# The first mixture of experts: split fp32r weights and single experts against plain fp32 weights and sorted pairs

## The chip, the cores and the metric

The kernel runs on one core of one Trainium2 chip. The metric is the device time of one execution in microseconds. Three runs of the kernel before took 2359.56 to 2362.71, with a median of 2362.55. The first mixture of experts is named "first mixture" below, the one of the second block "second mixture".

## The reference

Two transformer blocks on 256 tokens of width 1024. Block one puts 16 meta tokens in front (272 in all), runs a gated recurrence and a dense SwiGLU, then gated linear attention and the first mixture: 8 experts, each token goes to the best two.

```python
logits = (hf @ router).astype(jnp.float32)
top_logit, top_idx = lax.top_k(logits, TOP_K)
top_w = jax.nn.softmax(top_logit, axis=-1)
...
for e in range(N_EXPERTS):
    y = y + gates[:, e:e + 1] * swiglu(hf, w_in[e], w_out[e])
```

Each expert's `w_in` is 1024 x 7168 (3584 columns of gate, 3584 of up), its `w_out` 3584 x 1024, in fp32: 44 MB an expert, 352 MB for the eight. Only the 256 tokens behind the meta tokens are put out, and the kernel runs this mixture on those alone. Block two is attention of two kinds and the second mixture: 16 experts of width 512 in 4 groups, 101 MB of weights.

The inputs are drawn with seed 0, and several of them are then scaled (`gla_norm_g` and `rg_b_gates` by 8, for instance). The reference's own router, evaluated on these inputs, sends this many of the 256 tokens to each expert of the first mixture:

| expert | 0 | 1 | 2 | 3 | 4 | 5 | 6 | 7 |
|---|---|---|---|---|---|---|---|---|
| tokens | 64 | 59 | 60 | 71 | 72 | 45 | 69 | 72 |

In the second mixture the fullest expert has 45 tokens. With the same draw but without the scaling the first mixture's counts would be 69, 62, 68, 62, 65, 62, 59, 65. Of the 69 tokens of expert 6, the five that are nearest to leaving it lead their third-best expert by 0.003, 0.016, 0.022, 0.035 and 0.039 in the logit; the other tokens nearest to joining it are 0.002, 0.007 and 0.053 away.

## The kernel before

The program is written out by hand for each engine; semaphores order the engines. In the first mixture an expert's tokens are picked out by a matmul with a 0/1 matrix (`sel`), up to 128 of them: a token's column is its rank among the tokens of that expert. The weights come in chunks of 1 MB (128 partitions x 2048 fp32), 42 for an expert: 28 of gate and up (4 row blocks x 512 columns), 14 of down (2 row blocks x 1024 columns). SP issues them into four raw slots (`load_chunks`, L473). For precision each chunk is split into two fp32r numbers: ScalarE copies the high part (`split_hi`, L447), VectorE subtracts to get the low part (`split_lo`, L455), and TensorE makes three products (`mm3`, L422 to L424) with the tokens as the stationary operand, also split (`xh`, `xl`; `ah`, `al`). A chunk is 4 x 3 matmuls over 512 columns. Four activation blocks are transposed at a time (L1427), and the output is put back to its tokens by matmuls with the transposed 0/1 matrix (`scatter`, L1436), which add up in four PSUM banks over all experts; at the end VectorE adds them to `h` (L1709).

The ranks also decide on a second round. `dve_moe_ranks` takes the largest count of the eight and compares it with 128; the result is `flags[:, 0:1]`. Behind the round all engines meet, each loads that flag, and where it isn't zero (`moe_again`, L1719 to L1725) all experts are run once more for the tokens of ranks 128 to 255. Only behind this branch does SP load the weights of the next stage (`w_in` of block two).

The second mixture works in another way. Two experts of 64 tokens at most lie side by side in the array (`pe_pairs`): one takes output partitions 0 to 63, the other 64 to 127, in plain fp32 without a split (L1975 for gate and up, L1999 for down), from a ring of 13 slots (`load_ring`, L1904). A chunk there is one contiguous run of 8 KB in each partition. There a flag for more than 64 tokens leads to three more rounds. Plain fp32 matmuls in 32-column pieces also stand in the first stage of the kernel (`pe_modulation`, L568).

VectorE and POOL work out a relative-position bias beside the first mixture (L1877, L1879), which is needed in block two.

Of the kernel before, what the change touches and what calls it, by code (L numbers as in the profile page):

```python
# [7 lines left out]
F32 = mybir.dt.float32  # L8
# [11 lines left out]
CW = 2048  # L20
NRAW, NSPL = 4, 3
NRING, CAP = 13, 64
LAMBDA_INIT = 0.8 - 0.6 * math.exp(-0.3 * 0)
# [92 lines left out]
class Stream:  # L116


    def __init__(self, raw, hi, lo, pe):
        self.raw, self.hi, self.lo, self.pe = raw, hi, lo, pe  # L120
        self.chunks, self.split, self.index, self.stop = [], [], {}, None
# [13 lines left out]
def build(nc, d, out):  # L135
# [14 lines left out]
    with ExitStack() as own:  # L150
        right = lambda name, shape, dt=F32: own.enter_context(nc.sbuf_tensor(name, shape, dt, side="right"))
        xh = right("xh", [128, 8, T], F32R)
        xl = right("xl", [128, 8, T], F32R)
        raw = right("raw", [128, NRAW, CW])
        whi = right("whi", [128, NSPL, CW], F32R)
        wlo = right("wlo", [128, NSPL, CW], F32R)
    right = lambda name, shape, dt=F32: ctx.enter_context(nc.sbuf_tensor(name, shape, dt, side="right"))
# [85 lines left out]
    def plan_moe(S, key, ne, F, f):  # L243
        for what, e_ in moe_order(ne, F):
            wg, wu, wd = f(e_)
            if what == "u":
                for j in range(F // 512):
                    for nm, w in (("g", wg), ("u", wu)):
                        for kh in range(2):
                            S.add((key, e_, nm, j, kh), 128, CW, by_rows(w[512 * kh:512 * kh + 512], 512 * j, 4, 512))  # L250
            else:
                for j in range(F // 256):
                    S.add((key, e_, "d", j), 128, CW, by_blocks(wd, j, 128))

    f1 = lambda e_: (d["moe_w_in"][0, e_][:, 0:3584], d["moe_w_in"][0, e_][:, 3584:7168], d["moe_w_out"][0, e_])
    f2 = lambda e_: (d["w_gate_2"][0, e_], d["w_up_2"][0, e_], d["w_down_2"][0, e_])
    plan_moe(M, "m1", 8, 3584, f1)
# [21 lines left out]
    R2 = Stream([Sig(sem(f"s_ring{i}_in")) for i in range(NRING)], None, None, pe)  # L279
# [3 lines left out]
    class Again:  # L283


        def __init__(self, key, ne, F, f):
            self.pe, self.act, self.dve = (Sig(sem(f"s_{key}_{n}_done")) for n in ("pe", "act", "dve"))
            self.S = Stream([Sig(sem(f"s_{key}_raw{i}_in")) for i in range(NRAW)], Sig(sem(f"s_{key}_hi")),
                            Sig(sem(f"s_{key}_lo")), self.pe)
            plan_moe(self.S, key, ne, F, f)  # L290
            self.bank = Banks(bank.ps)
# [7 lines left out]
    class Again2(Again):  # L299


        def __init__(self, keys):
            self.pe, self.act, self.dve = (Sig(sem(f"s_m2_{n}_done")) for n in ("pe", "act", "dve"))
            self.S = Stream([Sig(sem(f"s_m2_ring{i}_in")) for i in range(NRING)], None, None, self.pe)
            for key in keys:
                plan_pairs(self.S, key)
            self.bank = Banks(bank.ps)

# [59 lines left out]
    def moe_tiles(F):  # L368
        return dict(hh=ph("hh", [128, 2, 1024], F32R), hl=ph("hl", [128, 2, 1024], F32R),
                    ah=ph("ah", [128, max(F // 128, 8), 128], F32R), al=ph("al", [128, max(F // 128, 8), 128], F32R),  # L370
                    sg=ph("sg", [128, 2, 512]), sel=ph("sel", [128, 2, 2, 128], F32R),
                    selT=ph("selT", [128, 4 if F == 512 else 3, 2, 128], F32R), gs=ph("gs", [128, 4]),
                    yh=ph("yh", [128, 1024], F32R), yl=ph("yl", [128, 1024], F32R),
                    y=ph("y", [128, 2, 1024]), rk=ph("rk", [128, 2, 16]), one=ph("one", [128, 128]), cnt=ph("cnt", [128, 2]))

    w1 = moe_tiles(3584)
    pi = ph("pi", [128, 2], I32)
    rb = ph("rb", [128, 128])
    dl = ph("dl", [128, 30, 4])
    j2 = ph("j2", [128, 2, 2], I32)  # L380
    g2f = ph("g2f", [128, 2, 2])
    yf = w1["y"].rearrange("p t n -> p (t n)")
    rel, stp, pkb = yf[:, 0:384], yf[:, 384:768], yf[:, 768:1024].bitcast(I32)
# [859 lines left out]
    def dve_gla(e, s):  # L1243
# [104 lines left out]
        dve.label(("pre_gla",))  # L1348
        dve_ln_finish(e, "ln2", 2, XTILES)
# [3 lines left out]
    def pool_gla_end(e):  # L1353
        pool_ln(e, 2, (pe, "end_gla"), (act, "end_gla"), (dve, "pre_gla"))


    def moe_shape(ne, F):

        return ne, F // 128, F // 512, (2 if F == 512 else 1), (4 if F == 512 else 3)

    def gather_steps(F):

        return (1, 2, 3, 3, 4) if F == 512 else (5, 6, 7, 8, 9)

    PARTS = [("h", 0), ("l", 0), ("h", 1), ("l", 1)]

    def pe_moe_ranks(e, C, w, ne):
# [4 lines left out]
        e.matmul(p[:, 16:16 + ne], w["one"][:, :], masks[:, 0, 0:ne], start=False, stop=True)  # L1372
        e.matmul(p[:, 32:32 + ne], w["one"][:, :], masks[:, 0, 0:ne], start=True, stop=False)
        e.matmul(p[:, 32:32 + ne], w["one"][:, :], masks[:, 1, 0:ne], start=False, stop=True).then_inc(C.pe.s, C.pe.up(("rank", ne)))
# [9 lines left out]

    def pe_moe(e, C, key, ne, F, w, extra=None):
        ne, nf, nj, nb, ns = moe_shape(ne, F)
        S, bk = C.S, C.bank
        Y = {(t, q): bk.take(e, key, "Y", t, q) for t in range(2) for q in range(2)}
        steps = gather_steps(F)

        def choose_sel(x):
            sel = w["sel"][:, x % 2]
            p = bk.take(e, key, "sel", x)
            e.wait_ge(C.dve.s, C.dve.at(key, "sel", x))
            for t in range(2):
                e.transpose(p[:, 128 * t:128 * t + 128], sel[:, t, :].bitcast(F32), idn)
            for t in range(2):
                ins = e.matmul(p[:, 256:257], sel[:, t, :].bitcast(F32), gates[:, t, x:x + 1], start=t == 0, stop=t == 1)
            ins.then_inc(C.pe.s, C.pe.up((key, "sel", x)))
            bk.give((key, "sel", x), (C.act, key, "gs", x))  # L1400

        def part(x, i):
            hl, q = PARTS[i]
            src, sel = w["hh" if hl == "h" else "hl"], w["sel"][:, x % 2]
            p = bk.take(e, key, "part", x, i)
            for k in range(4):
                for t in range(2):
                    ins = e.matmul(p[:, 128 * k:128 * k + 128], src[:, t, 512 * q + 128 * k:512 * q + 128 * k + 128], sel[:, t, :],  # L1408
                                   start=t == 0, stop=t == 1)
            ins.then_inc(C.pe.s, C.pe.up((key, "part", x, i)))  # L1410
            bk.give((key, "part", x, i), (C.dve if hl == "l" and nb == 2 else C.act, key, "part", x, i))

        def gather(x, step):
            if x >= ne:
                return
            if step == steps[0]:
                choose_sel(x)
            for i in range(4):
# [1518 lines left out]
```

## Time and profile before

| | us |
|---|---|
| median of three runs | 2362.55 |
| the profiled execution | 2359.87 |
| its span | 2358.0 |
| TensorE busy in the span | 2104.1 (89%) |
| VectorE busy | 1467.5 (62%) |
| ScalarE busy | 1167.4 (50%) |
| granted TensorE clock, mean | 0.923 |
| first mixture, first gate matmul to last addition | 796.1 to 1832.0 |

The span is the time from the first to the last instruction that the profile shows. A window names a stretch of it in microseconds from its start. A row of instructions names the line, the engine, the operation and the tiles as out<-in. "PEld" is the weight load of TensorE, "SPq" the queue of SP. A plain fp32 matmul shows as two MATMUL records, an fp32r matmul as one. Windows have the granted TensorE clock as a share of 2.4 GHz, and the bytes that the core's DMA engines moved.

### The profile page before, as it was taken

To read this page: it belongs to the slowest core of one execution; us is meant where nothing else is said; L and a number is where in the kernel's file an instruction comes from. 1 tells how busy PE (TensorE), PEld (TensorE's weight loads), DVE (VectorE), ACT (ScalarE), POOL (GpSimd) and SP (SyncE) were. 2 spreads that over 40 slices of the span, in tenths; PEclk is the share of its full clock that TensorE was granted. 3 is DMA by queue.
4 is the path that set the end of the run, shared out by engine and by line. 5 is a ranking of instruction groups with operands and counts; after the bars stand their busy time and mean duration, and the time that the engine had idled before them with its cause. 6 is when DMAs were issued, how large, how long until landed. Compare 5 with 4: busy or idle time off the path is not lost.

```text
span 2358.0 us, 27547 instructions
## 1 busy us (share of the span) xinstructions
PE 2104.1 (89%) x11221; PEld 1662.7 (71%) x11221; DVE 1467.5 (62%) x1550; ACT 1167.4 (50%) x1234; POOL 693.1 (29%) x298
## 2 busy tenths in 40 slices
PE   7698998996787699999999999999999586769997
PEld 6585998664775677878787878788877485644442
DVE  6454545215445589898989898888887565440112
ACT  5842444113323377767677776767776344121110
POOL 2000000000000299999999999300000100000000
PEclk9898999996897699999999999999999687859998
DMA  5554455326325399999999999999997540329995
GB/s 188 159 173 147 161 178 168 110 82 206 122 91 199 99 319 356 326 365 324 352 332 352 341 346 348 325 369 333 362 348 288 167 156 18 116 86 406 419 420 231
DMA packets 266924, 582.96 MB, mean 247 GB/s; under 512 B 11161, under 2 KB 101930, under 8 KB 254496
## 3 DMA queue, kind: packets, MB, share of 16 engines
q1 hardware_dynamic: 264176, 575.09, 68.9%
q0 software_dynamic: 2608, 5.97, 1.0%
q8 instruction: 93, 1.52, 0.3%
q14 instruction: 47, 0.39, 0.0%
HBM read 579.96 MB, written 1.05 MB: 246 GB/s over the span
## 4 chain that ended last, share of the span: by engine, by line
PE 73%; DVE 9%; ACT 8%; DMA 5%; issue 5%; SPq 0%; POOL 0%; DVEq 0%; ACTq 0%; POOLq 0%
PE ps L422 19%; PE ps L423 18%; PE ps L424 18%; PE ps L1975 5%; ACT whi L447 4%; PE ps L1999 2%; DVE wlo L455 2%; DMA raw<-in_moe_w_in 2%; PE ps L1408 1%; PE ps L1427 1%; DMA raw<-in_gla_w_in 1%; DVE sg L1658 1%; PE ps L480 1%; PE ps L1960 1%; PE ps L1942 1%
## 5 line engine op out<-in xcount | busy, mean ns | idle before, releaser
L455 DVE TENSOR_TENSOR wlo<-raw,whi 128x2048 fp32r<-128x2048 f32 (+3 forms) x433 | 1033.4, 2395 | 451.7 <-ACT whi L447 448.6
L447 ACT ACTIVATE whi<-raw 128x2048 fp32r<-128x2048 f32 (+3 forms) x433 | 822.5, 1902 | 513.7 <-PE ps L424 411.3
L422 PE MATMUL ps<-whi,xh 128*128 128x512 f32 (+3 forms) x1264 | 476.9, 377 | 9.2 <-DVE xl L522 5.5
L423 PE MATMUL ps<-wlo,xh 128*128 128x512 f32 (+3 forms) x1264 | 468.9, 371 | 0.0
L424 PE MATMUL ps<-whi,xl 128*128 128x512 f32 (+3 forms) x1264 | 467.8, 370 | 0.0
L1877 POOL TENSOR_SCALAR y<-y,dl 128x384 f32<-128x384 f32 x120 | 389.5, 3246 | 12.2
L637 POOL DMA_DIRECT2D lnt<-in_ln_gain x4 | 2.2, 552 | 1023.0 <-DVE xl L522 687.6
L422 PEld LDWEIGHTS ps<-whi,xh 128*128 128x128 f32 (+1 forms) x1264 | 239.8, 190 | 52.9 <-DVE xl L522 5.4
L424 PEld LDWEIGHTS ps<-whi,xl 128*128 128x128 f32 (+1 forms) x1264 | 239.4, 189 | 43.5
L423 PEld LDWEIGHTS ps<-wlo,xh 128*128 128x128 f32 (+1 forms) x1264 | 240.1, 190 | 38.7
L1879 POOL TENSOR_TENSOR bias<-bias,y 128x384 f32<-128x384 f32 x120 | 258.3, 2152 | 10.0
L422 PE MATMUL ps<-xh,whi 128*128 128x272 f32 (+1 forms) x712 | 211.2, 297 | 9.5 <-DVE wlo L455 9.5
L424 PE MATMUL ps<-xh,wlo 128*128 128x272 f32 (+1 forms) x712 | 209.6, 294 | 0.0
L423 PE MATMUL ps<-xl,whi 128*128 128x272 f32 (+1 forms) x712 | 209.2, 294 | 0.0
L422 PE MATMUL ps<-whi,ah 128*128 128x512 f32 x448 | 178.4, 398 | 0.0
L423 PE MATMUL ps<-wlo,ah 128*128 128x512 f32 x448 | 177.0, 395 | 0.0
L424 PE MATMUL ps<-whi,al 128*128 128x512 f32 x448 | 176.9, 395 | 0.0
L422 PEld LDWEIGHTS ps<-xh,whi 128*128 128x128 f32 (+1 forms) x712 | 134.8, 189 | 11.0 <-DVE wlo L455 9.8
L423 PEld LDWEIGHTS ps<-xl,whi 128*128 128x128 f32 (+1 forms) x712 | 134.8, 189 | 0.5
L424 PEld LDWEIGHTS ps<-xh,wlo 128*128 128x128 f32 (+1 forms) x712 | 134.2, 188 | 0.5
L2102 DVE TENSOR_TENSOR sg<-sg,ps 128x512 f32<-128x512 f32 x8 | 5.5, 688 | 154.1 <-PE ps L1975 154.1
L422 PEld LDWEIGHTS ps<-whi,ah 128*128 128x128 f32 x448 | 84.0, 187 | 23.2 <-issue 2.5
(501 smaller groups left out, 2630.8 us busy)
## 6 DMA issues: line engine op xcount, KB each, us to landing
raw<-in_moe_w_in SPq DMA_DIRECT2D x224, 1024.0 KB, 6.1
raw<-in_moe_w_out SPq DMA_DIRECT2D x112, 1024.0 KB, 5.8
ring<-in_w_gate SPq DMA_DIRECT2D x29, 1024.0 KB, 11.4
raw<-in_ffn_w_in SPq DMA_DIRECT2D x28, 1024.0 KB, 5.1
ring<-in_w_down SPq DMA_DIRECT2D x26, 1024.0 KB, 10.1
raw<-in_w_ada SPq DMA_DIRECT2D x24, 1024.0 KB, 5.2
ring<-in_w_up SPq DMA_DIRECT2D x20, 1024.0 KB, 9.6
raw<-in_ffn_w_out SPq DMA_DIRECT2D x14, 1024.0 KB, 4.9
```

Of the source, the lines that this page charges most:

```text
L422: e.matmul(o, lh, rh, start=start, stop=False)
L423: e.matmul(o, lh, rl, start=False, stop=False)
L424: return e.matmul(o, ll, rh, start=False, stop=stop)
L447: e.activation(whi[0:rows, s % NSPL, 0:n], raw[0:rows, i % NRAW, 0:n], ACT.Copy).then_inc(S.hi.s, S.hi.up((s,)))
L455: e.tensor_tensor(wlo[0:rows, s % NSPL, 0:n], raw[0:rows, i % NRAW, 0:n], whi[0:rows, s % NSPL, 0:n].bitcast(F32), ALU.subtract).then_inc( ...
L480: ins = e.transpose(p[:, c:c + n], src(t, k), idn[0:n, 0:n])
L1408: ins = e.matmul(p[:, 128 * k:128 * k + 128], src[:, t, 512 * q + 128 * k:512 * q + 128 * k + 128], sel[:, t, :], start=t == 0, stop=t == 1)
L1427: ins = e.transpose(p[:, 128 * i:128 * i + 128], w["sg"][:, n % 2, 128 * i:128 * i + 128], idn)
L1877: e.tensor_scalar(stp[:, :], rel[:, :], float(th), dl[:, i, hh:hh + 1], ALU.is_ge, ALU.mult).then_inc(pool.s, pool.up())
L1879: e.tensor_tensor(bias[:, hh, :], bias[:, hh, :], stp[:, :], ALU.add).then_inc(pool.s, pool.up())
L1975: ins = e.matmul(p[64 * v:64 * v + 64, :], xg[:, kk_, u + 64 * v:u + 64 * v + 64], both[v][:, k, :], start=kk_ == 0, stop=kk_ == 7)
L1999: ins = e.matmul(D[q][64 * v:64 * v + 64, :], w["ah"][:, x % 2, f, 64 * v:64 * v + 64], both[v][:, i, 512 * q:512 * q + 512], start=f == 0 ...
```

## The change

The first mixture is rewritten on the pattern of the second. The experts are numbered by places: expert 0 has place 0, and the others follow by falling number of tokens. Pair x takes the expert of rank x (A) and the one of rank 7 - x (B). A has 96 columns: 64 side by side with B's 64, and 32 more in four pieces of 32 output partitions, each with a quarter of the weight columns. Weights are plain fp32, in a ring of 11 slots, without a split; DMA addresses of all but expert 0 come from a register that SP loads from `perm`. The first 8 chunks of expert 0 are issued ahead of its partner's. Gate and up go in groups of 1024, 1024, 1024 and 512 columns. Output goes to `h` after each pair (`gather_out`). `dve_places` sorts, and sets the flag where an A has more than 96 or a B more than 64 tokens. Where the flag is set, three further rounds follow (`m1b`, `m1c`, `m1d`), each over all experts, for the ranks from 96r in A and 64r in B. The layer norm's gain and shift are applied behind the routing instead of ahead of it.

```diff
+NRING1, NMORE1, CAP_A, CAP_B = 11, 1, 96, 64
+NP1 = 4
+GROUPS = [(0, 1024), (1024, 1024), (2048, 1024), (3072, 512)]
...
+        w_in, w_out = d["moe_w_in"][0], d["moe_w_out"][0]
+
...
+        def chunk(x, u, nm, gi, j):
+            if nm == "d":
+                part = lambda v: w_out[bass.ds(v, 1), 256 * j:256 * j + 256, :].rearrange("e (p k) n -> p (e k) n", p=128)
+                m = 2
             else:
...
+                o, n = GROUPS[gi]
+                o, m = o + (3584 if nm == "u" else 0), 2048 // n
+                part = lambda v: w_in[bass.ds(v, 1), 128 * m * j:128 * m * j + 128 * m, o:o + n].rearrange("e (k p) n -> p (e k) n", p=128)
+            pieces = lambda s, v: [(s.rearrange("p (k n) -> p k n", k=m), part(v))]
...
+        for x in range(NP1):
+            steps = [(nm, gi, j) for gi, (_, n) in enumerate(GROUPS) for nm in "gu" for j in range(n // 256)]
+            steps += [("d", 0, j) for j in range(14)]
+            ahead = 8 if x == 0 else 0
+            for u in range(2):
+                for s in steps[:ahead]:
+                    chunk(x, u, *s)
+            for s in steps[ahead:]:
+                for u in range(2):
+                    chunk(x, u, *s)
...
+    ROUNDS1, ROUNDS2 = ("m1b", "m1c", "m1d"), ("m2b", "m2c", "m2d")
+    again1, again2 = Again("m1", NRING1, plan_first, ROUNDS1), Again("m2", NRING, plan_pairs, ROUNDS2)
...
+    def load_first(e, C, main):
+
+        place = {}
+        for i, ((key, x, _, _, _, u), _, _, pieces, _, _) in enumerate(C.S.chunks):
+            slot, before = SLOTS1[i % NRING1]
+            if i >= NRING1:
+                e.wait_ge(C.pe.s, C.pe.at("ring", C.S.name, i - NRING1))
+            elif main:
+                for sig, *mark in before:
+                    e.wait_ge(sig.s, sig.at(*mark))
+            s = 2 * x + u
+            if s and (key, s) not in place:
+                e.wait_ge(dve.s, dve.at("perm"))
+                v = e.value_load(perm[0:1, s:s + 1], min_val=0, max_val=7)
+                place[key, s] = 0 if Sig.counting else v
+            for dst, src in pieces(slot, place[key, s] if s else 0):
+                e.dma_start(dst, src).then_inc(C.S.raw[i % NRING1].s, C.S.raw[i % NRING1].up((i,), by=16))
+
...
+        e.scalar_tensor_tensor(key, p[:, 32:40], 8.0, io, ALU.mult, ALU.subtract).then_inc(dve.s, dve.up())
...
+        e.tensor_scalar(key[:, 0:1], key[:, 0:1], 4096.0, None, ALU.add).then_inc(dve.s, dve.up())
...
+        e.tensor_tensor(pick[:, :, :], key.unsqueeze(1).to_broadcast([128, 8, 8]), key.unsqueeze(2).to_broadcast([128, 8, 8]),
+                        ALU.is_gt).then_inc(dve.s, dve.up())
+        e.wait_ge(dve.s, dve.n)
+        e.tensor_reduce(rank, pick[:, :, :], AX.X, ALU.add).then_inc(dve.s, dve.up())
...
+        e.tensor_scalar(back, rank, -1.0, 7.0, ALU.mult, ALU.add).then_inc(dve.s, dve.up())
...
+        for u, r in enumerate((rank, back)):
+            e.tensor_tensor(pick[:, :, :].rearrange("p (x u) n -> p x u n", u=2)[:, :, u, :], r.unsqueeze(1).to_broadcast([128, 4, 8]),
+                            io[:, 0:4].unsqueeze(2).to_broadcast([128, 4, 8]), ALU.is_equal).then_inc(dve.s, dve.up())
...
+        pick_out(back.unsqueeze(1), many.unsqueeze(1), 1)
+        e.wait_ge(dve.s, dve.n)
+        over = back.rearrange("p (x u) -> p u x", u=2)
+        for u, n in enumerate((CAP_A, CAP_B)):
+            e.tensor_scalar(over[:, u, :], over[:, u, :], -float(n), None, ALU.add).then_inc(dve.s, dve.up())
+        e.wait_ge(dve.s, dve.n)
+        e.tensor_reduce(w1["cnt"][:, 0:1], back, AX.X, ALU.max).then_inc(dve.s, dve.up())
+        e.wait_ge(dve.s, dve.n)
+        e.tensor_scalar(flags[:, 0:1], w1["cnt"][:, 0:1], 0.0, None, ALU.is_gt).then_inc(dve.s, dve.up(("flag", "m1")))
...
+            for gi, (o, n) in enumerate(GROUPS):
                 for nm in "gu":
-                    p = bk.take(e, key, nm, x, j)
-                    for kh in range(2):
-                        wh, wl = (a.rearrange("p (k n) -> p k n", k=4) for a in weights(e, S, (key, x, nm, j, kh)))
-                        for k in range(4):
-                            kk_ = 4 * kh + k
-                            ins = mm3(e, p[:, :], xh[:, kk_, u:u + 128], xl[:, kk_, u:u + 128], wh[:, k, :], wl[:, k, :], kk_ == 0, kk_ == 7)
-                        ins.then_inc(C.pe.s, C.pe.up(used(S, (key, x, nm, j, kh)), (key, nm, x, j)))
-                        if kh:
-                            bk.give((key, nm, x, j), (C.act, key, "silu", x, j) if nm == "g" else (C.dve, key, "mul", x, j))
+                    ps_ = [bk.take(e, key, nm, x, gi, b) for b in range(n // 512)]
+                    po = bk.take(e, key, nm + "o", x, gi)
+                    for j in range(n // 256):
+                        m = 2048 // n
+                        both = pair_weights(e, C, SLOTS1, (key, x, nm, gi, j), m)
+                        for k in range(m):
+                            kk_ = m * j + k
+                            for b in range(n // 512):
+                                for v in range(2):
+                                    e.matmul(ps_[b][64 * v:64 * v + 64, :], a[:, kk_, 64 * v:64 * v + 64],
+                                             both[v][:, k, 512 * b:512 * b + 512], start=kk_ == 0, stop=kk_ == 7)
+                        for k in range(m):
+                            kk_ = m * j + k
+                            for c in range(4):
+                                ins = e.matmul(po[32 * c:32 * c + 32, 0:n // 4], a[:, kk_, 128:160], quarter(both[0][:, k, :], n, c),
+                                               start=kk_ == 0, stop=kk_ == 7)
+                        ins.then_inc(C.pe.s, C.pe.up(*pair_used(C, (key, x, nm, gi, j)), (key, nm, x, gi)))
...
-                        if before >= 0 and step in (2, 3):
-                            scatter(before, step - 2)
-                        gather(x + 1, step)
-                        if nb == 1 and step % 4 == 1 and step > 1:
-                            turn(x, step // 4 - 1)
+                        if step == 2 and before >= 0:
+                            scatter(before)
+                        if x + 1 < NP1 and step == 10:
+                            choose_sel(x + 1)
+                        if x + 1 < NP1 and 11 <= step < 15:
+                            part(x + 1, step - 11)
...
+            for j in range(14):
...
+                        for v in range(2):
+                            e.matmul(D[q][64 * v:64 * v + 64, :], w["ahm"][:, f, 64 * v:64 * v + 64],
+                                     both[v][:, i, 512 * q:512 * q + 512], start=f == 0, stop=f == 27)
+                for q in range(2):
+                    for i in range(2):
+                        c = 2 * q + i
+                        ins = e.matmul(Do[32 * c:32 * c + 32, :], w["aho"][:, 2 * j + i, :], both[0][:, i, 512 * q:512 * q + 512],
+                                       start=j == 0, stop=j == 13)
...
+    def first_again(e, engine):
+
+        C = again1
+        wait_every(e, main, "round_m1")
+        e.wait_ge(pool.s, pool.at("round_m1"))
+        with e.If(e.value_load(flags[0:1, 0:1], min_val=0, max_val=1) != 0):
             if engine == "sp":
...
+                load_first(e, C, False)
+            for r, key in enumerate(ROUNDS1):
+                if engine == "pe":
+                    pe_first(e, C, key, w1)
+                    C.pe.label(("end",))
+                elif engine == "act":
+                    act_first(e, C, key, w1)
+                    C.act.label(("end",))
+                elif engine == "dve":
+                    if r:
+                        e.wait_ge(C.dve.s, C.dve.n)
+                    dve_first(e, C, key, w1, r + 1)
+                    C.dve.label(("end",))
...
+        act_top2(e, "m1")
+        e.wait_ge(dve.s, dve.at("ln2", "full"))
         act_moe_parts(e, "m1", lambda t: w1["hh"][:, t, :], lambda t: h[:, t, :])
...
         dve_top2_gates(e, "m1", 8)
-        dve_moe_ranks(e, w1, 8, flags[:, 0:1], 128)
-        e.wait_ge(dve.s, dve.n)
+        dve_places(e)
+        dve_ln_finish(e, "ln2", 2, XTILES)
+        e.wait_ge(dve.s, dve.n)
```

In TensorE's order the three products per block of a chunk give way to two shapes of plain matmul. The place is the start of the first mixture, behind the picking of the first tokens; `whi`, `wlo` are the split weights, `xh`, `xl` the split tokens, `ring` a ring slot, `xg` the tokens of a pair in one piece. Before:

```order
L1408 MATMUL ps<-sel,hl 128x128 x8
L422 MATMUL ps<-whi,xh 128x512
L423 MATMUL ps<-wlo,xh 128x512
L424 MATMUL ps<-whi,xl 128x512
L422 MATMUL ps<-whi,xh 128x512
```

After:

```order
L1524 MATMUL ps<-sel,hh 128x160
L1525 MATMUL ps<-sel,hl 128x160
L1583 MATMUL ps<-ring,xg 64x512 x8
L1588 MATMUL ps<-ring,xg 32x256 x8
L1583 MATMUL ps<-ring,xg 64x512 x8
```

Twelve matmuls of 128 output partitions for one chunk have become eight of 64 and eight of 32 for two chunks.

On SP's queue the rows between the last chunks of the attention block and the branch read so before (first and last of the first mixture):

```order
L473 DMA raw<-in_w_ada 128x8x256 x3
L473 DMA raw<-in_moe_w_in 128x4x512 x28
L473 DMA raw<-in_moe_w_out 128x2x1024 x14
...
L1725 TENSOR_LOAD flags
L1725 ISA x2
L1725 COMPARE_AND_BRANCH
```

And after:

```order
L484 DMA raw<-in_w_ada 128x8x256 x3
L1429 DMA ring<-in_moe_w_in 128x2x1024 x8
L1426 TENSOR_LOAD perm
L1426 ISA x2
L1429 ISA
L1429 DMA ring<-in_moe_w_in 128x2x1024
...
L1786 TENSOR_LOAD flags
L1786 ISA x2
L1786 COMPARE_AND_BRANCH
L1429 DMA ring<-in_moe_w_in 128x2x1024 x8
L1426 TENSOR_LOAD perm
```

Eight chunks of expert 0 stand ahead of the first load of `perm`, and behind the branch the chunks of the further rounds begin.

## Rows read from the trace of the kernel before

**Rows 1.** Windows: us, busy of five engines, PEclk, DMA share, GB/s.

```profile
796.00:1832.00 1036.00, 1018.40 (x4586) 820.84 (x4586) 900.56 (x520) 719.94 (x504) 660.61 (x244) 0.99 0.94 334
1000.00:1200.00 200.00, 198.70 (x888) 159.26 (x887) 183.73 (x94) 142.29 (x97) 193.43 (x71) 1.00 0.98 349
748.00:758.00 10.00, 1.93 (x9) 1.97 (x10) 6.45 (x8) 5.61 (x5) 0.00 (x0) 0.50 1.04 388
2160.00:2320.00 160.00, 158.26 (x836) 71.19 (x834) 17.04 (x41) 23.02 (x45) 0.00 (x0) 1.00 1.01 420
```

**Rows 2.** Groups by line, 1000 to 1200 us: busy, mean ns, idle before and its releaser.

```profile
L455 DVE TENSOR_TENSOR wlo<-raw,whi 128x2048 fp32r<-128x2048 f32 x67 | 168.9, 2535 | 16.0 <-ACT whi L447 15.3
L447 ACT ACTIVATE whi<-raw 128x2048 fp32r<-128x2048 f32 x67 | 128.5, 1919 | 47.7 <-PE ps L424 41.5 <-DMA raw<-in_moe_w_out 4.2 <-DMA raw<-in_moe_w_in 2.0
L422 PE MATMUL ps<-whi,xh 128*128 128x512 f32 x154 | 61.6, 400 | 0.0
```

**Rows 3.** Page, DMA issues: count, KB each, us to landing.

```profile
raw<-in_moe_w_in SPq DMA_DIRECT2D x224, 1024.0 KB, 6.1
raw<-in_moe_w_out SPq DMA_DIRECT2D x112, 1024.0 KB, 5.8
```

**Rows 4.** Timeline of TensorE, second mixture: start, us, line, tiles, count.

```profile
2143.56 0.28 PE L1942 MATMUL ps<-sel,hh 128*128 128x128 f32 x1
2143.67 0.28 PE L1943 MATMUL ps<-sel,hl 128*128 128x128 f32 x1
2143.88 0.64 PE L1975 MATMUL ps<-xslot,xg 128*64 128x512 f32 x1
...
2149.39 3.65 PE L1975 MATMUL ps<-ring,xg 128*64 128x512 f32 x16
2152.88 3.60 PE L1999 MATMUL ps<-ring,ah 128*64 128x512 f32 x16
```

**Rows 5.** Timeline of TensorE, 32-column matmuls of the modulation.

```profile
740.41 1.07 PE L568 MATMUL ps<-raw,silp 128*32 128x256 f32 x16
741.41 0.61 PE L556 MATMUL ps<-cst,row 128*128 128x1 f32 x4
```

**Rows 6.** Timeline of TensorE, the transposes of an activation block.

```profile
858.85 0.63 PE L1427 MATMUL ps<-cst,sg 128*128 128x128 f32 x4 [0.19 <-DVE sg L1658]
```

**Rows 7.** Chain of waits into the first mixture: start, us, what.

```profile
767.08 5.09 DMA lnt<-in_ln_bias
772.19 2.37 DVE h L644 x2
774.59 2.37 DVE h L648 x2
777.00 0.04 issue
777.04 1.06 ACT hh L1746
778.13 2.36 DVE hl L1752 x2
...
788.33 6.94 PE ps L1408 x32
...
796.10 0.76 PE ps L422
```

**Rows 8.** Chain of waits out of the first mixture.

```profile
1824.91 0.24 PE ps L424
...
1827.36 2.15 PE ps L1436 x8
1829.51 0.02 issue
1829.53 2.49 DVE h L1709 x4
...
1835.83 10.52 DMA raw<-in_w_in
```

More of the change, by code:

```diff
@@ L1383, in dve_moe_ranks, with wait_every @@
         e.tensor_scalar(flag, w["cnt"][:, 0:1], float(cap), None, ALU.is_gt).then_inc(dve.s, dve.up(("flag", ne)))
[L1385 to L1389, printed above, removed]
+    def wait_every(e, C, mark):
+        for sig in (C.pe, C.act, C.dve):
+            e.wait_ge(sig.s, sig.at(mark))
+    hi_at = lambda key: ring[:, NSPL + M.chunks[M.index[key]][4] % NSPL, :]
@@ new lines, in build, with ring_slots @@
+    lo_at = lambda key: ring[:, M.chunks[M.index[key]][4] % NSPL, :]
+    def ring_slots(nm, last, more, end):
+        split = [i for i in range(last - NRAW, last) if M.chunks[i][4] is not None]
+        out = [(ring[:, 2 * NSPL + i % NRAW, :], ((M.lo, M.chunks[i][4]),)) for i in split]
+        out += [(f((nm, i)), ((pe, "used", M.index[nm, i]),)) for i in (1, 2, 3) for f in (hi_at, lo_at)]
+        out += [(ring[:, 2 * NSPL + i % NRAW, :], ((pe, "used", i),)) for i in range(last - NRAW, last) if i not in split]
+        return out + [(a, ((pe, end), (act, end), (dve, end))) for a in more]
@@ new lines, in build, with load_ring @@
+    SLOTS1 = ring_slots("go", first, [more1[:, i, :] for i in range(NMORE1)], "end_gla")
+    def load_ring(e, C, slots, main):
+        for i, (_, _, _, pieces, _, _) in enumerate(C.S.chunks):
+            slot, before = slots[i % len(slots)]
+            if i >= len(slots):
+                e.wait_ge(C.pe.s, C.pe.at("ring", C.S.name, i - len(slots)))
+            elif main:
+                for sig, *mark in before:
+                    e.wait_ge(sig.s, sig.at(*mark))
+            for dst, src in pieces(slot):
+                e.dma_start(dst, src).then_inc(C.S.raw[i % len(slots)].s, C.S.raw[i % len(slots)].up((i,), by=16))
@@ new lines, in choose_sel, with part @@
+            ins.then_inc(C.pe.s, C.pe.up((key, "sel", x)))
+            bk.give((key, "sel", x), (C.act, key, "selT", x))
+            bk.give((key, "gs", x), (C.act, key, "gs", x))
+        def part(x, i):
+            sel = w["sel"][:, x % 2]
+            p = bk.take(e, key, "part", x, i)
+            for k in range(2):
+                for t in range(2):
+                    o, a = p[:, 160 * k:160 * k + 160], 256 * i + 128 * k
+                    e.matmul(o, w["hh"][:, t, a:a + 128], sel[:, t, 0:160], start=t == 0, stop=False)
+                    ins = e.matmul(o, w["hl"][:, t, a:a + 128], sel[:, t, 0:160], start=False, stop=t == 1)
+            ins.then_inc(C.pe.s, C.pe.up((key, "part", x, i)))
+            bk.give((key, "part", x, i), (C.act, key, "part", x, i))
```

639 lines of the change are left out of this document (270 added, 369 removed).

## The prediction

> **What bounds the kernel now.** I read the windows first. The first mixture takes 796 to 1832 us, 44% of the span, at a TensorE clock of 1.00, with TensorE busy for 199 of 200 us while VectorE has 184 and DMA moves 349 GB/s [rows 1]. The groups tell what the work is: in 200 us 67 chunks are split, at 2.5 us each on VectorE, which waits little (16 us, for ScalarE), and ScalarE in turn waits for the third product [rows 2]. So TensorE, fed by the splits, bounds the stage at about 3 us a chunk: 1036 us / 336 chunks = 3.08. The page's issues show 224 + 112 = 336 chunks of 1 MB, which is each weight once [rows 3]: the second round did not run, as it should not with at most 72 tokens against a limit of 128. The second mixture is what the first is to become: there DMA moves 420 GB/s over 160 us and TensorE has gaps between its weight loads [rows 1].
>
> **The change, part by part.** I do the sum first for one round, and then ask how many rounds there are.
>
> TensorE for a pair of chunks. Eight 64-column matmuls take 3.49 us (2149.39 to 2152.88, 16 records) [rows 4]. Eight 32-column matmuls over 256 columns take 1.00 us (740.41 to 741.41) [rows 5], so the four pieces do run beside each other: one after the other they would take 8 x 0.43 = 3.4 us, half of a side-by-side pair's 0.87 each. Each chunk pair also changes shape twice. Starts 0.11 us apart become 0.21 us where the shape changes [rows 4], so I take 0.1 us a change. The Trainium skill (TensorEngine Tiling, Key Properties) says that changing the tiling mode drains TensorE; by that rule each change would cost what is still in the array, and the trace's 0.1 us agrees with a short drain. By the rule's sense 84 changes a pair of experts speak against this change, and without them a pair would be 8 us shorter.
>
> A pair of experts then costs: 24 chunk pairs of gate and up at 3.49 + 1.00 + 0.2 = 4.69 make 112.6; the last group has sixteen short pieces a chunk pair, 32 records, which I price by their issue at 2.0 us: 4 x 5.69 = 22.8; down has four pieces over 512 columns, streamed like one side-by-side pair, 0.87: 14 x 4.56 = 63.8. Then 35 transposes at 0.63 / 4 = 0.16 [rows 6] make 5.5, picking the next tokens 32 x 0.11 x 160 / 128 = 4.5 [rows 4] plus 2.5 for the 0/1 matrices, 16 scatter matmuls at 2.15 / 8 = 0.27 [rows 8] 4.3, and their changes of shape about 1.5. Sum: 217.5 us, 870 for four pairs.
>
> DMA for the same. 84 chunks for a pair of experts. With runs of 2 KB, as the first mixture's weights have now, a free stretch shows 388 GB/s; with 8 KB, as in the second mixture, 420 [rows 1]. That is 2.70 and 2.50 us a chunk. The change has 48 chunks of 4 KB runs, not in the trace and bounded by these two; I take the middle, 2.60; 8 of 2 KB; 28 of 8 KB. Sum 124.8 + 21.6 + 70.0 = 216.4 us, 866 for the round. The two streams are thus equal, and with equal streams each other's small waits add up; eleven slots hold five chunk pairs, some 25 us, which smooths most of it. I take 222 us a pair, 888 a round. Bounds: 208 (TensorE without shape changes and with 3.42 for eight) and 252 (each chunk at the 349 GB/s of the first mixture now, 3.00 us) [rows 1].
>
> Splits. 336 copies on ScalarE and as many subtractions on VectorE go (128.5 and 168.9 us per 67) [rows 2]. They run beside TensorE, so they save nothing beyond the bound already counted. SP's loads of `perm` and its address arithmetic stand between DMAs with 2.5 us for each; I cost them at nothing, between 0 and 1 us for each of the 8 loads a round.
>
> Start. Now the layer norm's wait for its shift (5.09), its finish (4.74), the split of the tokens (3.4) and the picking (6.94) stand in the chain up to 796.10 [rows 7]. The change puts routing ahead of the finish, so the 5.09 are covered; it adds about 25 small VectorE operations, 24 pieces of 0/1 matrix, and parts of 160 columns instead of 128: 6.94 x 1.25 = 8.7. I put that at 15 us more less 5: the first gate matmul at about 806. Eight chunks of expert 0 have then landed and three of its partner's are due, so the start costs no more. Bounds: 796 to 815.
>
> End. Scaling, scatter and the additions take 7 us behind the last product (1824.91 to 1832.02) [rows 8] and stay. The round ends at 806 + 888 + 7 = 1701, against 1832: 131 us saved.
>
> **The number of rounds.** This decides the time. The limit is no longer 128. `dve_places` adds 4096 to the key of expert 0, so expert 0 takes the first A place whatever its count. With the counts 64, 59, 60, 71, 72, 45, 69, 72 the order is 0, 4, 7, 3, 6, 2, 1, 5. A has 64, 72, 72, 71 tokens, all under 96. B has the last four: 69, 60, 59, 45. Expert 6 with 69 tokens is above 64, the difference is 5, the largest of the eight, and the flag is 1. Sorted without that addition, A would be 72, 72, 71, 69 and B 64, 60, 59, 45, and the flag 0. And the branch behind the flag isn't one round but three, each over all 336 chunks; for the last two all 0/1 matrices are empty, and the work is the same. For the flag to stay 0 five of expert 6's tokens would have to go elsewhere, the fifth of them over a logit distance of 0.039.
>
> The further rounds cost 3 x 888 = 2664, plus the way in: 3.8 us from the last addition to the next DMA issue, as now (1832.02 to 1835.83) [rows 8], and about 15 until the first product; plus 7 at the end. That is 2690. Between the rounds TensorE loses some 15 us for picking, which the 888 hold (870 + 15).
>
> Sum against the profiled execution: 2359.9 - 131 + 2690 = 4919. Its 2359.87 is 2.7 below the median of 2362.55. I predict 4920 us.
>
> **Rivals.**
> - *One round* (the other side). If the flag stays 0, the time is 2359.9 - 131 = 2229 us, faster by 5.6%. It decides at 64 tokens in the fullest B. For it: the unscaled draw would have 69, 68, 65, 65 in A and 62 at most in B, so another set of inputs in the timed run would do. Against it: the inputs as the reference states them.
> - *DMA stays at today's rate.* If the first mixture's 349 GB/s [rows 1] is what these weights can be read at, a round is 1008 us: start 806, end 1821, 11 saved; 3 x 1008 + 26 = 3050; 5399 us. For it: the DMA share is 0.98 at 349 GB/s, so the engines look busy. Against it: the same runs moved at 388 GB/s when TensorE didn't hold them up, with a share of 1.04. The Trainium skill (DMA: Bandwidth & Descriptors, Where 436 GB/s comes from) gives about 358 GB/s as HBM's limit per core. This trace's 420 over 160 us is above that, so I don't use it; by it a round would be an estimated 984 us.
> - *The 32-column pieces don't overlap* inside this pattern: 2.4 us more for most chunk pairs, about 100 a pair of experts, 317 in all, 1268 a round, 6430 us. Rows 5 speak against it.
> - *The rounds are shorter than I think*: 208 us a pair gives 832 a round, end at 1645 (187 saved), 3 x 832 + 26 = 2522: 4695 us.
>
> **How the numbers follow.** Four rounds at 4700 to 5150: 0.77, the likeliest case, with that as its own range. Four rounds with DMA slower, up to 5400: 0.07. Four rounds below 4700: 0.02. Pieces that don't overlap: 0.01. One round: 0.13. The range 4695 to 5400 holds 0.84. A measurement of this kernel can tell 0.2% (5 us) from no change. Slower by more than that: 0.87, in all cases of four rounds. Faster: 0.125, nearly all of the one-round case. Within 0.2%: 0.005, one round with a slow stream that happens to land there.
>
> **What would show it.** DMA issues of the mixture's weights: 4 x 336 = 1344 instead of 336, and 1.4 GB moved for it. Four stretches of like shape, each near 888 us, with DMA at 395 to 410 GB/s. ScalarE and VectorE below a tenth or two in them. Chunk pairs on TensorE 4.6 to 4.8 us apart where it isn't waiting; eight 32-column matmuls near 1 us. First gate matmul at 800 to 815. From the last round on, attention and the second mixture as before, some 525 us. The prediction is wrong if the issues are 336, or if a round is outside 832 to 1008 us.

## The result and the profile after

The changed kernel takes 4868.87 us (median of four runs, 4863.26 to 4871.36) against 2362.63 (median of four runs of the kernel before): 2.060 times as long, 95% interval 2.057 to 2.064. The forecast was 4920 in a range of 4695 to 5400. The profiled execution took 4863.26 us with a span of 4861.5.

The page's DMA issues count how often the weights were read (tiles, queue, count, KB each, us to landing):

```profile
ring<-in_moe_w_in SPq DMA_DIRECT2D x814, 1024.0 KB, 18.2
ring<-in_moe_w_out SPq DMA_DIRECT2D x409, 1024.0 KB, 20.1
more<-in_moe_w_in SPq DMA_DIRECT2D x82, 1024.0 KB, 18.2
more<-in_moe_w_out SPq DMA_DIRECT2D x39, 1024.0 KB, 20.2
```

These are 1344 chunks, four times the 336 of [rows 3]. The page's 40 slices show the same without a count. Behind the first seven, DMA is busy for nine tenths or more in twenty-eight slices, but for four that hold an end or a start of a round, and DVE and ACT show zeros there (under a tenth).

```profile
DVE  5553443000000000000000000000000000025401
ACT  6342321000000000000000000000000000015211
DMA  5554445999999889999998999999899999983297
GB/s 168 157 171 139 127 139 193 410 413 412 411 412 406 340 344 413 407 415 410 413 410 324 413 410 413 407 416 407 324 410 413 412 411 412 405 306 106 87 399 328
```

Cut at the last addition of each round (L1740), the windows of the changed kernel are these; columns as in [rows 1]:

```profile
802.30:1675.30 873.00, 832.03 (x5568) 300.17 (x5568) 48.06 (x96) 54.11 (x119) 311.83 (x243) 0.99 0.98 391
1675.30:2574.60 899.30, 840.25 (x5628) 307.67 (x5628) 51.83 (x121) 55.51 (x124) 0.00 (x0) 0.98 1.00 401
2574.60:3460.40 885.80, 842.01 (x5628) 306.66 (x5628) 51.77 (x120) 55.51 (x124) 0.00 (x0) 0.99 1.00 399
3460.40:4342.70 882.30, 838.60 (x5628) 305.33 (x5628) 51.78 (x120) 55.51 (x124) 0.00 (x0) 0.99 0.98 391
4342.70:4861.50 518.80, 404.79 (x2224) 264.02 (x2224) 184.67 (x455) 138.57 (x288) 7.55 (x12) 0.86 0.60 229
```

The first round ends at 1675.3 us where it ended at 1832.0 [rows 8]: 156.7 us saved. Three more rounds take 899.3 + 885.8 + 882.3 = 2667.4. What follows takes 518.8 instead of 2358.0 - 1832.0 = 526.0. The sum, 2358.0 - 156.7 + 2667.4 - 7.2 = 4861.5, is the span. What is left to explain is why there are four rounds and what sets the length of one.

At the start of the second round the chain of waits (start, us, what) shows how the way in looks, and then the step:

```profile
1674.05 1.30 DVE h L1740 x2
1675.50 0.28 SPq L1786
1675.80 0.16 SPq L1786
1676.18 0.39 SPq L1429
...
1684.38 17.93 DMA ring<-in_moe_w_in
1702.45 6.32 PE ps L1583 x16
1708.77 1.00 PE ps L1588 x16
1709.77 3.58 PE ps L1583 x16
1713.35 1.00 PE ps L1588 x16
```

SP reads the flag and, being told yes, issues the first chunk of another round within 2 us of the last addition. Here the chain goes through the partner's first chunk, the ninth in order, which lands at 1702.3: the way in takes 27.1 us, from the last addition to the first product. In the third and fourth round, whose first chunks are loaded before the round ahead of them has ended, it takes 12.1 and 12.7 us. A chunk pair is then 3.58 + 1.00 = 4.58 us of TensorE, against 4.69 in the forecast.

### The profile page after: what moved, and what is told of

Same layout as the page of the kernel before. It is cut to its first block, busy times and chain, and to the rows that moved or that the text cites. A ratio compares the mean times of both kernels' runs of the same rounds, so it can differ in the third digit from the quotient of the medians.

```text
span 4861.5 us, 67437 instructions
## 1 busy us (share of the span) xinstructions
PE 4435.3 (91%) x29109; PEld 2058.7 (42%) x29109; DVE 776.3 (16%) x1568; ACT 662.1 (14%) x1218; POOL 346.6 (7%) x298
## 3 DMA queue, kind: packets, MB, share of 16 engines
HBM read 1636.93 MB, written 1.05 MB: 337 GB/s over the span
## 4 chain that ended last, share of the span: by engine, by line
PE 58%; DMA 29%; SPq 4%; DVE 4%; ACT 3%; issue 1%; POOL 0%; DVEq 0%; ACTq 0%
PE ps L1583 24%; DMA ring<-in_moe_w_out 17%; DMA ring<-in_moe_w_in 8%; PE ps L1588 7%; SPq L1429 4%; PE ps L433 4%; PE ps L434 4%; PE ps L435 4%; PE ps L1619 4%; PE ps L2007 2%; DMA more<-in_moe_w_in 2%; PE ps L2031 1%; PE ps L1624 1%; PE ps L1558 1%; PE ps L1536 1%
## 5 line engine op out<-in xcount | busy, mean ns | idle before, releaser
L1583 PE MATMUL ps<-ring,xg 128*64 128x512 f32 x6512 | 1648.2, 602 | 81.8 <-DMA ring<-in_moe_w_in 50.9
L1583 PEld LDWEIGHTS ps<-ring,xg 128*64 128x64 f32 x6512 | 494.2, 137 | 910.0 <-issue 865.1
L1619 PE MATMUL ps<-ring,ahm 128*64 128x512 f32 x3272 | 817.7, 597 | 66.6 <-DMA ring<-in_moe_w_out 61.4
L1619 PEld LDWEIGHTS ps<-ring,ahm 128*64 128x64 f32 x3272 | 269.2, 136 | 543.6 <-issue 543.6
L1588 PE MATMUL ps<-ring,xg 128*32 128x256 f32 (+1 forms) x7472 | 441.2, 359 | 0.0
L1588 PEld LDWEIGHTS ps<-ring,xg 128*32 128x32 f32 x7472 | 195.8, 109 | 392.2 <-issue 332.0
L1583 PE MATMUL ps<-more,xg 128*64 128x512 f32 x656 | 298.7, 598 | 6.7 <-DMA ring<-in_moe_w_in 3.6
L466 DVE TENSOR_TENSOR wlo<-raw,whi 128x2048 fp32r<-128x2048 f32 (+6 forms) x97 | 213.7, 2208 | 303.8 <-ACT whi L458 303.7
L1624 PE MATMUL ps<-ring,aho 128*32 128x512 f32 x1632 | 217.3, 605 | 0.0
L1767 DVE SCALAR_TENSOR_TENSOR yl<-ps,gs,yh 128x512 fp32r<-128x512 f32 x32 | 22.6, 746 | 1100.3 <-ACT yh L1705 1100.3
L1940 POOL TENSOR_SCALAR lnt<-lnt,h 128x384 f32<-128x384 f32 x120 | 188.6, 1572 | 12.2
## 6 DMA issues: line engine op xcount, KB each, us to landing
ring<-in_moe_w_in SPq DMA_DIRECT2D x814, 1024.0 KB, 18.2
more<-in_moe_w_in SPq DMA_DIRECT2D x82, 1024.0 KB, 18.2
ring<-in_w_down SPq DMA_DIRECT2D x26, 1024.0 KB, 10.2
```

What stands on the lines that cost most here:

```text
L466: e.tensor_tensor(wlo[0:rows, s % NSPL, 0:n], raw[0:rows, i % NRAW, 0:n], whi[0:rows, s % NSPL, 0:n].bitcast(F32), ALU.subtract).then_inc( ...
L1583: e.matmul(ps_[b][64 * v:64 * v + 64, :], a[:, kk_, 64 * v:64 * v + 64], both[v][:, k, 512 * b:512 * b + 512], start=kk_ == 0, stop=kk_ == 7)
L1588: ins = e.matmul(po[32 * c:32 * c + 32, 0:n // 4], a[:, kk_, 128:160], quarter(both[0][:, k, :], n, c), start=kk_ == 0, stop=kk_ == 7)
L1619: e.matmul(D[q][64 * v:64 * v + 64, :], w["ahm"][:, f, 64 * v:64 * v + 64], both[v][:, i, 512 * q:512 * q + 512], start=f == 0, stop=f == 27)
L1624: ins = e.matmul(Do[32 * c:32 * c + 32, :], w["aho"][:, 2 * j + i, :], both[0][:, i, 512 * q:512 * q + 512], start=j == 0, stop=j == 13)
L1940: e.tensor_scalar(stp[:, :], rel[:, :], float(th), dl[:, i, hh:hh + 1], ALU.is_ge, ALU.mult).then_inc(pool.s, pool.up())
```

## Experiments

Each is the changed kernel but for the edit shown. "Last addition" is the end of the mixture in the trace.

**Sorted by tokens alone.**

```diff
-        e.tensor_scalar(key[:, 0:1], key[:, 0:1], 4096.0, None, ALU.add).then_inc(dve.s, dve.up())
-        e.wait_ge(dve.s, dve.n)
...
-            ahead = 8 if x == 0 else 0
+            ahead = 0
...
-            if s and (key, s) not in place:
+            if (key, s) not in place:
```

> The changed kernel without the addition that puts expert 0 first and without chunks ahead: all places by number of tokens, A 72, 72, 71, 69, B 45, 59, 60, 64. Theory (the flag decides): one round, 336 loads of the mixture's weights, about 4869 - 2667 (the three further rounds of the changed trace) = 2202 us, and less by up to 20 if the start without chunks ahead lets DMA run at full rate from the first step. Rival (the further rounds have another cause, or more than one cause): still near 4869. Rival on the start: SP must wait for the sort at about 780 us before any weight is loaded, and the time is 2202 or more.

Measured: 2189.61 us, 0.928 of before (0.925 to 0.931). The branch is not taken. SP's wait for the sort does no harm that shows: DMA moves 346 GB/s from 790 to 800 and 408 from 800 to 810, and the first product starts at 806.0. That is 3.7 us later than in the changed kernel, but the version with seven slots below, which waits for the sort in the same way, starts at 799.6.

**Another expert first.** The edit above removes two things, the addition and the chunks ahead. This control keeps both, and keeps each engine's instructions in the same order; only the forced expert is one with 72 tokens.

```diff
-        e.tensor_scalar(key[:, 0:1], key[:, 0:1], 4096.0, None, ALU.add).then_inc(dve.s, dve.up())
+        e.tensor_scalar(key[:, 7:8], key[:, 7:8], 4096.0, None, ALU.add).then_inc(dve.s, dve.up())
...
-            for dst, src in pieces(slot, place[key, s] if s else 0):
+            for dst, src in pieces(slot, place[key, s] if s else 7):
```

> The changed kernel with expert 7 (72 tokens) put first in place of expert 0 (64 tokens); chunks ahead kept. The same instructions but for one column and one address. B then has 45, 59, 60, 64. Theory: one round, 2202 us. Rival (something other than the 69 tokens of expert 6 in B sets the flag): near 4869.

Measured: 2201.56 us, 0.933 (0.931 to 0.936). The page now has the weights once (the chunks in the extra slot, 21 and 9, bring them to 336):

```profile
ring<-in_moe_w_in SPq DMA_DIRECT2D x203, 1024.0 KB, 18.2
ring<-in_moe_w_out SPq DMA_DIRECT2D x103, 1024.0 KB, 20.1
```

So the difference of 2667 us hangs on which expert is forced into A. With expert 0 there, 69 tokens are in a B of 64; with expert 7 there, 64 are. The forecast of 2202 us came from the changed kernel's trace by taking the three rounds away, and it was met within 1 us.

**One further round instead of three.**

```diff
-    ROUNDS1, ROUNDS2 = ("m1b", "m1c", "m1d"), ("m2b", "m2c", "m2d")
+    ROUNDS1, ROUNDS2 = ("m1b",), ("m2b", "m2c", "m2d")
```

> The changed kernel with one further round behind the flag in place of three. Theory (each round costs the same whether it has tokens or not): 4869 - 886 - 882 = 3101 us. Rival (empty rounds are cheaper or dearer than the one with 5 tokens): away from 3101 by more than 20.

Measured: 3107.5 us (two runs), 1.317 (1.313 to 1.321), 6.5 above the expectation and inside its 20. That is 4868.87 - 3107.5 = 1761 us for two rounds, 881 each, and both are rounds without a token. The round with the 5 tokens was 899.3 in the changed kernel's trace, and it is the one with the long way in. Counted from its first product to its last addition it took 872.1 us, against 873.0 for the first round and 873.7 and 869.6 for the two empty ones: a round costs the same whether it has tokens or not.

**Chunks ahead only in the first round.**

```diff
-            ahead = 8 if x == 0 else 0
+            ahead = 8 if x == 0 and key == "m1" else 0
```

> The changed kernel with the 8 chunks of expert 0 ahead only in the first round; in the three further rounds each chunk is followed by its partner's. Theory (with chunks ahead the ring frees one slot a step in order, so DMA runs at half its rate for 8 steps, some 16 us a round): 4869 - 3 x 16 = 4820 us. Rival (TensorE's gap between the rounds, 21 us, hides it, or the ring catches up): 4869 within 5.

Measured: 4821.19 us, 2.044 (2.039 to 2.049), 48 us less than the changed kernel, as expected. By the traces the three rounds are 19.4, 14.5 and 12.0 us shorter, so the sum was met but not by three equal parts. In the windows at the start of the third round, first the changed kernel from 2590 us on, then the same stretch here, the ring's part can be seen:

```profile
2590.00:2600.00 10.00, 10.00 (x66) 3.22 (x64) 0.00 (x0) 0.00 (x0) 0.00 (x0) 0.90 0.35 111
2600.00:2610.00 10.00, 10.00 (x70) 3.24 (x68) 0.00 (x0) 1.36 (x3) 0.00 (x0) 1.00 0.67 224
2610.00:2620.00 10.00, 10.00 (x70) 3.10 (x66) 0.00 (x0) 0.00 (x0) 0.00 (x0) 1.00 0.71 251
```

```profile
2570.00:2580.00 10.00, 10.00 (x68) 3.22 (x66) 0.00 (x0) 0.00 (x0) 0.00 (x0) 0.96 0.63 198
2580.00:2590.00 10.00, 10.00 (x72) 3.11 (x72) 0.00 (x0) 1.36 (x3) 0.00 (x0) 1.00 0.99 401
2590.00:2600.00 10.00, 10.00 (x82) 3.28 (x76) 0.00 (x0) 0.00 (x0) 0.00 (x0) 1.00 1.03 410
```

The last column goes to 401 GB/s with the second row here, and stays at 224 and 251 in the changed kernel. Slots are refilled in order. With eight chunks of one expert in a row, a step of TensorE frees two slots, but the second of them stands eight places further on and SP waits at the one in between: one chunk of 1.05 MB in 4.58 us is 229 GB/s.

The second round has another cost on top. There nothing has been loaded when the round begins, and the first product needs the partner's first chunk, which stands ninth in the changed kernel and second here. The first product of that round, in the changed kernel and then here (start, us, line, tiles, count, idle time before it and what ended that):

```profile
1702.45 6.32 PE L1583 MATMUL ps<-ring,xg 128*64 128x512 f32 x16 [14.18 <-DMA ring<-in_moe_w_in]
1686.03 5.69 PE L1583 MATMUL ps<-ring,xg 128*64 128x512 f32 x16 [0.79 <-ACT xg L1655]
```

From the last addition it comes after 27.1 us there and after 13.7 here, so 13.4 of that round's 19.4 us are this wait and only 6 the ring. In the other two rounds the first product comes 12 to 13 us after the last addition in both kernels.

**Expert 7 first, no chunks ahead.**

```diff
-            ahead = 8 if x == 0 else 0
+            ahead = 0
```

> The control with expert 7 first (2201.6 us) without chunks ahead: expert 7's and its partner's chunks alternate from the start, so the second one waits for the sort. Theory (chunks ahead cost the ring half of its rate for 8 steps, and nothing is gained by them since the first product waits for the tokens anyway): 2190, as the version without a first expert (2189.6). Rival (the difference of 12 us came from the sort or the address of the first expert): 2201.

Measured: 2187.19 us, 0.927 (0.925 to 0.928). It is the fastest version that does all the work, not to be told from the one without a forced expert.

**TensorE without most of its short pieces.** On the version sorted by tokens alone; the start and stop marks of the pieces that are left are set to match.

```diff
-                        for k in range(m):
+                        for k in range(m if j == 0 else 0):
...
-                for q in range(2):
+                for q in range(2 if j == 0 else 0):
```

> The version sorted by tokens alone, one round, in which the 32-column pieces are worked out only for the first chunk of each sum, so the tokens 65 to 96 of A come out wrong: 3/4 of the short pieces of gate and up and 13/14 of those of down go, about 34 us of TensorE for each pair of experts, 135 in all. Theory (both streams nearly equal, DMA a little longer): the time falls to DMA's own, 336 x 2.55 = 857 us from about 781 on plus 12 at the end, so the stage ends at 1650 instead of 1666: 2174 us. Rival (TensorE bounds and DMA has room): 2060 to 2100.

Measured: 2186.76 us, 0.927 (0.925 to 0.929); the version that it stands on has 0.928 (0.925 to 0.931). The same stretch of both, sorted first, without the pieces below:

```profile
900.00:1600.00 700.00, 677.17 (x4620) 240.04 (x4618) 40.02 (x83) 43.51 (x97) 225.27 (x176) 1.00 1.02 411
```

```profile
900.00:1600.00 700.00, 566.45 (x3056) 213.28 (x3053) 40.84 (x83) 42.13 (x94) 220.56 (x172) 1.00 1.02 411
```

TensorE loses 111 us of busy time in 700, DMA moves the same 411 GB/s, and the time stays. What TensorE was spared it waits for chunks instead (900 to 1650 us; what was waited for, us, times, longest):

```profile
PE ps L1581 <- DMA ring<-in_moe_w_in: 63.0, 54, 1.8
PE ps L1617 <- DMA ring<-in_moe_w_out: 62.1, 48, 1.4
```

The rival (TensorE bounds) is refuted. The size was off: 16 us had been expected, since the forecast saw TensorE's own waits in the time, and there are hardly any to win. DMA alone sets the length once it runs without a break.

**Seven slots.** Again on the version sorted by tokens alone.

```diff
-NRING1, NMORE1, CAP_A, CAP_B = 11, 1, 96, 64
+NRING1, NMORE1, CAP_A, CAP_B = 7, 1, 96, 64
...
-    SLOTS1 = ring_slots("go", first, [more1[:, i, :] for i in range(NMORE1)], "end_gla")
+    SLOTS1 = ring_slots("go", first, [more1[:, i, :] for i in range(NMORE1)], "end_gla")[:NRING1]
```

> The version sorted by tokens alone with 7 ring slots in place of 11. Theory (a chunk lands 18 us after its issue only because seven others are queued ahead of it; one alone takes 4.7 us): five chunks in flight still fill DMA, 2190 to 2200 us. Rival (the 18 us are a latency that needs the depth): 5 MB in 18 us are 290 GB/s, a round of 1210 us, 2540 us.

Measured: 2206.32 us, 0.935 (0.933 to 0.938), a little above the expected range and far from the rival's 2540. The window, and the landing times of the gate and up chunks issued in it, here and then in the version with eleven slots:

```profile
900.00:1600.00 700.00, 667.06 (x4552) 242.42 (x4547) 40.02 (x83) 42.73 (x95) 219.46 (x172) 1.00 1.02 407
```

```profile
ring<-in_moe_w_in SPq DMA_DIRECT2D x180, 1024.0 KB, 10.2
ring<-in_moe_w_in SPq DMA_DIRECT2D x161, 1024.0 KB, 18.2
```

A chunk lands after 10.2 us instead of 18.2, and the rate falls by only 1% (407 against 411). The 18 us are a queue, not a latency. Four slots fewer cost some 17 us. Some 7 of them are the 1% in these 700 us. Part of the rest lies at the start, where the smaller ring is full before the first product: from 800 to 810 us DMA moves 61 GB/s, against 408 with eleven slots.

**Three and five chunks ahead.** On the control with expert 7 first.

```diff
-            ahead = 8 if x == 0 else 0
+            ahead = 3 if x == 0 else 0
```

> The control with expert 7 first and 3 chunks ahead in place of 8 (2201.6 us) or none (2187.2 us). Theory (the stage is bound by DMA's bytes; chunks ahead bring bytes forward, but each one also takes a ring slot that is freed one a step in order): three come some 8 us early and slow the ring for only three steps, 2180 to 2187 us. Rival (any chunk ahead costs in proportion, 14 us for 8): 2192 us.

> The same with 5 chunks ahead. Theory: five steps at one chunk a step, each some 2 us below DMA's rate, against 12 us of bytes brought forward: 2184 to 2193 us. Rival (cost in proportion): 2196 us.

Measured: 2190.96 us, 0.929 (0.927 to 0.931), and 2195.6 us, 0.930 (0.928 to 0.932). Both lie at the rival's figures (2192 and 2196), and both outside the theory's ranges (2180 to 2187 and 2184 to 2193). The theory, that a few chunks ahead gain what they bring forward, fell. From the first product to the last addition the traces have 859.5 us with none ahead, 863.0 with three, 866.0 with five and 872.9 with eight; the starts lie within some 5 us, from 801.4 to 806.4. Why nothing is gained can be read in windows of the control with eight (first) and of the one with none (second):

```profile
779.00:790.00 11.00, 0.00 (x0) 0.00 (x0) 9.57 (x21) 2.00 (x2) 2.13 (x4) 0.50 0.85 304
790.00:801.00 11.00, 9.00 (x60) 8.45 (x60) 9.00 (x62) 2.36 (x6) 1.53 (x2) 0.50 0.01 3
725.00:850.00 125.00, 96.04 (x585) 58.84 (x585) 43.02 (x163) 21.02 (x42) 50.49 (x43) 0.78 0.52 188
```

```profile
779.00:790.00 11.00, 0.00 (x0) 0.00 (x0) 9.57 (x20) 2.00 (x2) 2.13 (x4) 0.50 0.94 365
790.00:801.00 11.00, 9.00 (x60) 8.45 (x60) 9.02 (x61) 2.25 (x6) 0.00 (x0) 0.50 0.96 344
725.00:850.00 125.00, 97.70 (x593) 58.87 (x591) 43.12 (x163) 21.03 (x42) 48.56 (x42) 0.78 0.60 231
```

With eight ahead the ring is full at 790 us and DMA stands still (3 GB/s) until the first product frees a slot. With none it starts later, and has nearly filled the same eleven slots by then. By 850 us it has moved 231 x 125 = 28.9 MB against 23.5: 5.4 MB or 13 us more, which is all but 0.3 us of the 13.4 between 872.9 and 859.5. By the windows nearly all of it is moved after 810 us, while the control with eight ahead is held to one slot a step.

## Why the prediction was right

**The number of rounds** was the step that carried it, and it holds as put: the forced first place sends the 69 tokens of expert 6 to a B of 64, and the branch is three full rounds. The first two runs with another order of experts have one round each, the run with one further round lies at 3107.5. The rival of one round, 2229 us, was the right number for another assignment: measured 2187 to 2202.

**Length of a round.** Forecast 888 us, and 2690 for the three with their way in; measured 2667.4, 889 on average. That 889 meets 888 is in part luck. The first round was forecast at 895 with its end and took 873.0, and the way into the second was forecast at 18.8 us (3.8 and 15) and took 27.1. The parts:

- *DMA.* Forecast 2.60 us a chunk with 4 KB runs, halfway between two rows. In stretches of gate and up the version sorted by tokens has 409 to 413 GB/s, 2.55 us. Down, with 8 KB runs, has 418 to 422, as taken. Around the change from gate and up to down, where the last group's 2 KB runs fall, 395 to 400 (taken: 388). Over a whole round the changed kernel has 391 to 401, at the low end of the 395 to 410 that were to show it, since the pauses count in it.
- *TensorE's chunk pair.* 4.58 us against 4.69; the shape change is already in the 3.58 and 1.00. The trace bears out that the four short pieces run side by side. That rival is refuted (by its own terms its time is 6439, not 6430), and so is the one of 349 GB/s: the DMA share of 0.98 in [rows 1] wasn't a limit of the engines, since 1.02 now goes with 411 GB/s.
- *The mis-sized term* is the last group's sixteen short pieces over 128 columns. I priced them by records at 2.0 us. In the timeline the next row starts 1.05 us after them (1153.67 to 1154.72):

```profile
1153.67 1.13 PE L1588 MATMUL ps<-ring,xg 128*32 128x128 f32 x32
1154.72 3.65 PE L1583 MATMUL ps<-ring,xg 128*64 128x512 f32 x16
1158.31 1.13 PE L1588 MATMUL ps<-ring,xg 128*32 128x128 f32 x32
1159.63 3.66 PE L1583 MATMUL ps<-ring,xg 128*64 128x512 f32 x16 [0.19 <-DMA ring<-in_moe_w_in]
```

  Twice the records over half the columns take about the same time as the 1.00 us of the 256-column pieces: here the columns set it, not the records.
- *Equal streams.* TensorE needs some 6 us less than my 217.5 for a pair of experts by these terms (7 less in gate and up, 1 more in down, where a chunk pair takes 4.61 and not 4.56), so DMA leads alone, as the run without short pieces shows. What the 222 us held for coupling went in truth to the start of each round. The forecast didn't see that the chunks ahead hold DMA to one chunk a step for eight steps (14.5 and 12.0 us in two of the three further rounds, 6 in the other), nor that they put the partner's first chunk ninth where a round starts with an empty ring (13.4 us), nor did it spell out DMA's pause while TensorE picks the next round's tokens. The sum came out right by terms that were partly wrong in kind.

**Start and end.** First product at 802.3 (forecast 806, bounds 796 to 815), end of the first round at 1675.3 (forecast 1701). The 25.7 us too much there, 22.6 too much in the three further rounds and 7.2 in the part that follows are the 55.5 us between the sum of 4919 and the profiled 4863.3.

**The part that follows** was taken as unchanged and is 7.2 us shorter, with the same 2224 matmuls. This is the kernel before and then the changed kernel:

```profile
1832.00:2358.00 526.00, 412.14 (x2224) 270.79 (x2224) 185.34 (x456) 138.72 (x288) 7.21 (x12) 0.83 0.59 226
4342.70:4861.50 518.80, 404.79 (x2224) 264.02 (x2224) 184.67 (x455) 138.57 (x288) 7.55 (x12) 0.86 0.60 229
```

The granted clock is 0.86 against 0.83. The nine runs above have this part unchanged from the changed kernel, and there it takes 519.9 to 525.4 us at 0.84 to 0.86. So most of the 7.2 us is no more than the spread from one execution to another, and not a gain of the change.

**Where the gain of one round comes from.** A chunk costs 2.55 us of DMA in place of 3.08 us of TensorE behind a split. As the run without short pieces shows, a further gain would not come from TensorE. That fewer bytes or longer runs would bring one follows from the rates above, but no run tried it.

## What to carry to other kernels

Where a capacity with a costly fallback replaces one that never overflows, count the real data against it before pricing any instruction: here 5 tokens too many cost 2667 us, more than sixteen times the 161 us that the faster path saves (2362.6 to 2201.6). A forced order breaks what a sort guaranteed, so check the limits again behind every such exception. And prefetching one of two streams that share an in-order ring costs ring slots: here none, three, five and eight chunks ahead took 2187, 2191, 2196 and 2202 us. It could pay where the ring would otherwise be short at the first use, which wasn't tried.

## What the hardware showed beyond that

- A DMA whose address comes from a register issues as fast as a fixed one. The extra instruction on SP is 29 ns, and rates of 411 to 420 GB/s are kept. Issues of gate and up chunks, ns (shortest/median/longest), in the kernel before with fixed addresses, in the changed kernel, and with seven slots:

```profile
L1429 SPq MOVE ring<-in_moe_w_in x711: 29/29/29, 779.4 to 4243.1; - x178
L473 SPq DMA_DIRECT2D raw<-in_moe_w_in x224: 367/368/532, 728.3 to 1769.3; - x112
L1429 SPq DMA_DIRECT2D ring<-in_moe_w_in x814: 368/2202/7572, 731.9 to 4243.1; - x163
L1429 SPq DMA_DIRECT2D ring<-in_moe_w_in x224: 372/373/1726, 776.7 to 1578.4; - x112
```

  The median of 2.2 us in the changed kernel is not the register's doing. With seven slots instead of eleven, and the register, it is 0.37. Down chunks, with the register, 8 KB runs and eleven slots, have a median of 0.33. So the longer issues come with many chunks of 4 KB runs under way (18.2 / 2.55, some seven); what holds SP up then wasn't tried.

- The granted clock falls in the pause between two rounds. TensorE waits 4.3 us for VectorE's 0/1 matrices; the clock reads 0.84 in the window that holds this wait, 0.50 (the level of 1.2 GHz) in the next, in which the tokens are picked, and 0.90 in the one after. The first eight matmuls of the round then take 6.13 us to the next row instead of 3.58, in the same shape; in the second and fourth round they take 6.25 and 4.98:

```profile
2570.00:2580.00 10.00, 5.74 (x47) 3.81 (x46) 7.75 (x28) 0.66 (x2) 0.00 (x0) 0.84 1.03 412
2580.00:2590.00 10.00, 9.19 (x36) 6.82 (x37) 0.00 (x0) 1.75 (x4) 0.00 (x0) 0.50 0.43 173
```

```profile
2586.74 6.20 PE L1583 MATMUL ps<-ring,xg 128*64 128x512 f32 x16 [0.81 <-ACT xg L1655]
2592.87 1.07 PE L1588 MATMUL ps<-ring,xg 128*32 128x256 f32 x16
```
